# Delta rule: products of the four heads ordered by form, with a semaphore of its own for the state's product

**Profile.** How to read it: one execution, slowest core, us unless ns; L and a number is a source line. 1 busy time by engine, 2 the same in 40 slices (tenths; PEclk the granted TensorE clock), 3 DMA queues, 4 the chain that set the end, 5 groups by cost and what they waited for, 6 DMA issues and landing times.

```text
span 2489.0 us, 36045 instructions
## 1 busy us (share of the span) xinstructions
PE 2262.7 (91%) x12408; PEld 1702.1 (68%) x12409; DVE 1522.0 (61%) x2157; ACT 987.0 (40%) x1420; POOL 523.8 (21%) x528
## 2 busy tenths in 40 slices
PE   6979999979999978999997999999999999999992
PEld 2634444566766743678655888888888888888882
DVE  1159999955465547533973676657556755646655
ACT  2241112222122122331223676556556755645643
POOL 0000000022122100000002343333434433333340
PEclk8999999978798769999998999999999999999996
DMA  7010000000000022230534898879878887878964
GB/s 259 1 68 0 34 34 34 1 1 1 1 1 1 1 85 102 102 135 5 203 144 145 284 313 286 278 225 336 241 225 286 280 289 229 279 206 252 304 162 159
DMA packets 121842, 372.83 MB, mean 150 GB/s; under 512 B 16435, under 2 KB 22702, under 8 KB 121774
## 3 DMA queue, kind: packets, MB, share of 16 engines
q1 hardware_dynamic: 90462, 279.09, 29.7%
q0 software_dynamic: 30160, 88.64, 16.9%
q10 hardware_dynamic: 1152, 4.19, 0.4%
HBM read 321.01 MB, written 71.83 MB: 158 GB/s over the span
## 4 chain that ended last, share of the span: by engine, by line
PE 74%; DMA 11%; DVE 6%; issue 3%; ACT 3%; POOL 2%; ACTq 1%; POOLq 0%; SPq 0%; DVEq 0%; PEldq 0%
PE psum L942 66%; DMA arena<-xn_tokens,idx_now 10%; PE psum L1389 4%; POOL arena L543 2%; DMA arena<-in_ada_w_dram 1%; PE psum L1099 1%; PE psum L1404 1%; DVE arena L1557 1%; PE psum L1249 1%; DVE m L1556 1%; DVE arena L1647 1%; ACT wh L618 0%; ACT arena L618 0%; DVE arena L1649 0%; ACT wh_d L618 0%
## 5 line engine op out<-in xcount | busy, mean ns | idle before, releaser
L942 PE MATMUL psum<-arena 128*128 128x128 f32 (+7 forms) x3600 | 926.2, 410 | 37.3 <-ACT arena L618 10.6
L942 PEld LDWEIGHTS psum<-arena 128*128 128x128 f32 (+3 forms) x3600 | 539.7, 193 | 410.2 <-issue 346.3
L618 ACT ACTIVATE arena<-psum 128x512 f32<-128x512 f32 (+4 forms) x367 | 239.5, 654 | 670.2 <-PE psum L942 444.8
L1913 DVE SCALAR_TENSOR_TENSOR arena<-arena,psum 128x128 f32<-128x128 f32 x204 | 70.4, 346 | 268.1 <-ACT arena L910 267.3
L1868 DVE TENSOR_TENSOR wl<-raw,wh 128x2048 fp32r<-128x2048 f32 x96 | 216.7, 2284 | 11.2 <-ACT wh L618 11.1
L602 POOL DMA_INDIRECT moe_sum<-arena,idx_out x104 | 185.7, 1786 | 148.0 <-ACT arena L618 72.3
L942 PE MATMUL psum<-wl,xT_high 128*128 128x256 f32 x1632 | 212.3, 283 | 0.0
L942 PEld LDWEIGHTS psum<-wl,xT_high 128*128 128x128 f32 x1632 | 203.2, 192 | 0.0
L597 POOL TENSOR_TENSOR idx_out<-arena,idx_zero 128x1 int32<-128x1 int32 x104 | 96.0, 923 | 419.6 <-DMA moe_sum<-arena,idx_out 419.6
L618 ACT ACTIVATE wh<-raw 128x2048 fp32r<-128x2048 f32 x96 | 180.2, 1915 | 0.0
L1556 DVE MAX8 m<-arena 128x8 f32<-128x384 f32 (+5 forms) x192 | 171.4, 893 | 5.3
(11 more groups left out here) (318 smaller groups left out, 2980.1 us busy)
## 6 DMA issues: line engine op xcount, KB each, us to landing
raw<-in_exp_w_gate_dram SPq DMA_DIRECT2D x64, 1024.0 KB, 7.4
raw<-in_exp_w_up_dram SPq DMA_DIRECT2D x64, 1024.0 KB, 9.5
raw<-in_exp_w_down_dram SPq DMA_DIRECT2D x64, 1024.0 KB, 13.3
arena<-in_ada_w_dram SPq DMA_DIRECT2D x12, 2048.0 KB, 8.0
arena<-in_w_in_dram SPq DMA_DIRECT2D x5, 2048.0 KB, 7.8
arena<-in_x_dram SPq DMA_DIRECT2D x16, 512.0 KB, 11.1
wo<-in_w_out_dram SPq DMA_DIRECT2D x2, 2048.0 KB, 11.3
x_rows<-arena SPq DMA_DIRECT2D x8, 512.0 KB, 12.6
```

The costliest lines, as they stand in the source:

```text
L618: return act.activation(out_, in_, ACT.Copy, **kw)
L942: return pe.matmul(out_, lhsT, rhs, start=first, stop=last)
L1913: stt(out=hme[:, k * P:(k + 1) * P], in0=sge[:, k * P:(k + 1) * P], scalar=tf[:, bass.ds((b0 + b) * 2 + 5, 1)], in1=bank(BGU[k])[:, P:2 * ...
```

**Old kernel.**

| what | value |
|---|---|
| median of 3 runs (lowest, highest) | 2472.2 us (2457.45, 2476.32) |
| profiled execution: its own time, its span | 2490.7 us, 2489.0 us |
| granted TensorE clock, whole span | 0.943 |
| busy over the span: PE, DVE, ACT, POOL | 2262.7, 1522.0, 987.0, 523.8 us |
| delta rule, solve of tile 0 to the last state | about 510 to 904 us, PE busy 352.47 of 394 us |
| stretch 736 to 783 us | PE busy 42.05 of 47 us, granted clock 0.99 |
| stretch 642 to 671 us | PE busy 28.31 of 29 us, granted clock 0.56 |
| stretch 831 to 880 us | PE busy 47.13 of 49 us, granted clock 0.70 |
| stretch 880 to 904 us (last tile's chunks) | PE busy 19.24 of 24 us, granted clock 0.52 |

**Computes.**

```python
def step(S, inp):
    q_c, qk_c, u_c, w_c, k_c, gt = inp
    v_new = u_c - jnp.einsum("bhcd,bhde->bhce", w_c, S)
    o = jnp.einsum("bhcd,bhde->bhce", q_c, S) + jnp.einsum("bhij,bhje->bhie", qk_c, v_new)
    S = S * gt[..., None, None] + jnp.einsum("bhcd,bhce->bhde", k_c, v_new)
    return S, o
```

**Modification.**

`values` is split: its first product (solved matrix by values) goes to `solved_values`, called for chunk 0 ahead of the wait for the copy of `wT`, and for chunk 1 ahead of the wait for the state. In `values` the products with `wT` stand together, and behind them the products of `qdT` with the state, which were in `outputs` behind the wait for `vn`. In `outputs` the state's product `kd` comes first and signals the new semaphore `s_ds_full`, for which VectorE's `state` now waits; the products with `QKT` follow. In banks 7 and 3 the start mark is given once, for head 0, and the stop mark once, for the last head. The number of products is the same.

```diff
+            def solved_values(t, cc):
+                R = slice(cc * CHUNK, (cc + 1) * CHUNK)
+                for h in range(H):
+                    C = slice(h * DH + cc * CHUNK, h * DH + (cc + 1) * CHUNK)
+                    mm(bank(7)[R, HSL(h)], XT[t % 2][R, C], bv[t % 2][R, HSL(h)], h == 0, False)
+
             def values(t, cc):
...
                 for h in range(H):
                     C = slice(h * DH + cc * CHUNK, h * DH + (cc + 1) * CHUNK)
-                    mm(bank(7)[R, HSL(h)], XT[t % 2][R, C], bv[t % 2][R, HSL(h)], True, False)
-                    ins = mm(bank(7)[R, HSL(h)], wT[:, C], S_st[:, HSL(h)], False, True)
+                    ins = mm(bank(7)[R, HSL(h)], wT[:, C], S_st[:, HSL(h)], False, h == H - 1)
                 ins.then_inc(s_vn_full, 1)
+                for h in range(H):
+                    C = slice(h * DH + cc * CHUNK, h * DH + (cc + 1) * CHUNK)
+                    mm(bank(3)[R, HSL(h)], qdT[t % 2][:, C], S_st[:, HSL(h)], h == 0, False)
 
             def outputs(t, cc):
                 R = slice(cc * CHUNK, (cc + 1) * CHUNK)
                 pe.wait_ge(s_vn_ready, 2 * t + cc + 1)
                 for h in range(H):
+                    ins = mm(bank(4 + cc)[:, HSL(h)], kd[t % 2][R, HSL(h)], vn[R, HSL(h)], True, True)
+                ins.then_inc(s_ds_full, 1)
+                for h in range(H):
                     C = slice(h * DH + cc * CHUNK, h * DH + (cc + 1) * CHUNK)
-                    mm(bank(3)[R, HSL(h)], qdT[t % 2][:, C], S_st[:, HSL(h)], True, False)
-                    mm(bank(3)[R, HSL(h)], QKT[t % 2][R, C], vn[R, HSL(h)], False, True)
-                for h in range(H):
-                    ins = mm(bank(4 + cc)[:, HSL(h)], kd[t % 2][R, HSL(h)], vn[R, HSL(h)], True, True)
+                    ins = mm(bank(3)[R, HSL(h)], QKT[t % 2][R, C], vn[R, HSL(h)], False, h == H - 1)
                 ins.then_inc(s_ods_full, 1)
...
                 ins.then_inc(s_w_full, 1)
-                pe.wait_ge(s_w_ready, t + 1)
                 if more:
                     pe.wait_ge(s_dd_ready, t + 2)
+                solved_values(t, 0)
+                pe.wait_ge(s_w_ready, t + 1)
                 values(t, 0)
...
                     turn_k(t + 1, 2)
+                solved_values(t, 1)
                 values(t, 1)
...
             def state(t, cc):
-                dve.wait_ge(s_ods_full, 2 * t + cc + 1)
+                dve.wait_ge(s_ds_full, 2 * t + cc + 1)
```

More of the change, by code:

```diff
@@ L353, in build @@
         s_dx_full, s_dx_ready, s_w_full, s_w_ready, s_vn_full = (sem(n) for n in ("dx_full", "dx_ready", "w_full", "w_ready", "vn_full"))
+        s_ds_full = sem("ds_full")
         s_vn_ready, s_ods_full, s_s_ready, s_o_sq, s_oz_ready = (sem(n) for n in ("vn_ready", "ods_full", "s_ready", "o_sq", "oz_ready"))
```

**Effect.** The kernel now needs 1.4% less time.

| | kernel before | changed kernel |
|---|---|---|
| median (lowest to highest) | 2468.05 us (2457.45 to 2476.32), 4 runs | 2441.32 us (2435.88 to 2444.95), 4 runs |
| ratio, 95% interval | | 0.9862 (0.9825 to 0.9898) |
| profiled execution, span | 2490.7 us, 2489.0 us | 2444.17 us, 2442.4 us |
| granted clock of the profiled execution | 0.943 | 0.955 |

The change makes the kernel 1.0 to 1.8% faster by the interval of the ratio. The medians are 27 us apart, 1.1%; the ratio in the table, 1.4% less time, is not their quotient. 18 us were forecast. The profiled execution of the kernel before was slow for its kind (2490.7 us against a median of 2468), so its trace shows more loss than a typical run has.

The account below looks back on a forecast made before the run. Bound, by granted clock: at full clock a chain through VectorE, TensorE and GpSimd; at half clock TensorE, without gaps. Terms 6, 10 and 5 us, summed as 20, 18 taken off 2472.2 us: 2454 us, range 2436 to 2470 us.

Parts of the forecast that it names:

- term for the slow tiles: Three slower tiles: at half clock nearly all of the 4 us saved by grouped products counts, 10 us together.
- term for the full-clock tiles: Four full-clock tiles: cheaper products between state and Gram save 1.2 us per tile, up to 2 with what follows, 6 us together.
- Price of alternating forms: TensorE's chunk products: alternating 0.37 us each, grouped about 0.27; at half clock 0.62 against 0.50.
- The rival that 64-column forms would not overlap even when grouped: TensorE's chunk products: only the waits are gained, some 8 us, giving 2464 us; called weaker, no chance of its own.
- terms of 6, 10 and 5 us: Savings of four full-clock tiles, three slower tiles and the last tile, summed there to 20 us, of which 18 were taken.
- The clock: Granted clock taken as given per tile: four tiles at full clock, three slower; no saving was forecast from a higher clock.
- denser work could only bring the lower clock: Rival: two more tiles' chunk products get the lower clock, 24 us lost against 18 gained, about 2478 us; no own chance.
- Last tile: Last tile, with nothing to fill its waits: the moved products were estimated to save 5 us.

**Why the prediction was right and where it went wrong.**

The forecast was 2454 us, 18 us less, with "within 1%" as the likeliest outcome. Measured were 2441.3 us, a ratio of 0.9862 (0.9825 to 0.9898), and 0.9866 in a second measurement: over 1% faster. The sum missed on both sides. Its term for the slow tiles was too small by more than half, and its term for the full-clock tiles did not come at all, so that the total came nearer than its parts.

**The main cause.** Grouping the four heads' products by form is what made the kernel faster. With the grouping alone, every wait and semaphore as before, it took 2446.0 us (ratio 0.9915); with the products of `qdT` ahead of the wait for `vn` and a semaphore of its own for the state's product, but alternating forms, it took 2476.6 us (ratio 1.0031). The grouping works in two ways. Products get cheaper: eight in the same place, behind the same wait, took 2.10 us instead of 2.96 us. And TensorE keeps its upper clock in nearly all of the delta rule: where the kernel before has tiles of 48 and 52 us at a granted clock of 0.82 and 0.70, all tiles take 41 to 44 us at 0.92 to 0.96.

**Price of alternating forms: right.** It was read as 0.37 us against 0.27 us per product at full clock. Measured is 0.24 to 0.27 us for grouped ones. In the trace a change of form has a gap of 0.17 us ahead of the next weight load (0.33 us at half clock), and inside a run of one form these timelines show none. The Trainium skill, "TensorEngine Tiling (Array Packing)", Key Properties, says that changing the tiling mode drains TensorE; the trace agrees, with that gap. The rival that 64-column forms would not overlap even when grouped falls by the same rows. Two slips stand in the working and change nothing: at half clock its own rows give 0.53 us for a grouped product (1.78 and 0.33 us for four) and not 0.50, and its terms of 6, 10 and 5 us make 21 us and not 20.

**The clock: this step failed.** The prediction took the clock as given: three slower tiles would stay slow and save 10 us of cheaper products, and denser work could only bring the lower clock, as the way to a slower time. The opposite holds here. The three tiles lost 24.8 us in the two profiled runs, from 48.2, 51.9 and 48.2 us to 41.0, 41.0 and 41.6 us, and their clock rose from 0.82, 0.70 and 0.82 to 0.96, 0.96 and 0.92. (The profiled execution of the kernel before took 2490.7 us against a median of 2468.05 us, so a typical run gains less.) Alternating forms leave a gap at each switch, though the profile counts TensorE's matmuls as busy across it. With them the grant goes down to the lower level (1.2 of 2.4 GHz) in parts of the chunk stages, and with grouping alone it stays at 0.92 to 0.96 in all tiles but the last two (0.84). That these gaps are the reason is an inference; that the clock itself pays is shown. Eight products per tile that nobody reads, put into waits of the kernel before with all alternations left in, took it from 2481.0 to 2464.3 us (ratio 0.9946), with a mean clock of 0.956 to 0.964 against 0.943 to 0.958. The Trainium skill, "TensorE: Matmul & The Clock Gate", Part 1, puts it that the default state is throttled and that activity releases the throttle; this run agrees. A third to a half of the gain is the clock, by estimate. With twelve such products per tile in both kernels, at clocks of 0.95 to 1.00 and 0.96, the change was worth 16 us in the delta rule, of the 27 to 34 us that medians and ratio give. And runs with the same mean clock on one chip are 18 us apart at 0.957 (2456.1 and 2437.8 us) and 23 us at 0.958 (2457.8 and 2434.5 us), where the whole gain is 33 us by the ratio and 43 us by the medians.

**Full-clock tiles: right ahead of the Gram, missed behind it.** 1.2 to 2 us were forecast per tile, and the way to the product behind the Gram did get 1.9 us shorter (16.64 to 14.73 us). The whole tile gained 0.35 us (41.35 to 41.0), and over the three tiles at the upper clock nothing came of the 6 us that were forecast for four of them. TensorE now arrives early and waits 1.84 us for GpSimd's gate copy instead of 0.93, but that wait costs nothing: from the masking behind the Gram to TensorE's release the way over GpSimd takes 8.45 us, and took 8.50. The gain was given back as clock. The 24 matmuls behind the wait run at a lower clock, in 4.50 us instead of 2.96. In one tile of a second trace of the changed kernel the lower clock fell ahead of GpSimd's release, and that tile took 39.44 us, the full 1.9 us less. So this term failed by the same step, the clock taken as given.

**Last tile: the right sign, too small.** 5 us were forecast because nothing there can hide behind VectorE. With the twelve products added in both kernels, and so at nearly equal clock, the last two tiles' chunk stages with the solve between them gained 9.1 us; in the two profiled runs, where the kernel before was also at 0.66 there, 28 us (79.9 to 51.6).

**The moves.** Some products go ahead of waits, and the state's product is signalled sooner. VectorE's waits for that product fell from 50.0 us to 3.4 us over the delta rule, but grouping alone left only 14.4 us of them, and the moves with alternating forms 24.0 us. On top of the grouping the moves pay 5 us by medians and up to 13 us by ratios, a size that stays open, and those that were tried without the grouping pay nothing.

**What to carry to other kernels.**

Where small products of different shapes follow each other, order them by shape, all heads of one form and then the next; look at the weight loads in the timeline, since the gaps stand there and not in TensorE's busy share. Before a stretch at the lower clock is costed at that clock, ask what TensorE does just ahead of it: a change that keeps it streaming may give the stretch back its clock, and this can be worth nearly as much as the work saved. And when a stage gets shorter, follow the chain to the next engine that it meets, here GpSimd, and read the granted clock behind that meeting: what was won ahead of it can be lost there.

**What the runs showed of the hardware that was not expected.**

- The profile's busy share of TensorE does not tell its clock. The period from 640.18 to 692.06 us of the kernel before has PE busy 50.0 of 51.9 us and a clock of 0.70; the same work with grouped forms, busy 34.8 of 41.0 us, has 0.96. Part of that is the lower clock's own doing, as each product takes longer at it.
- What a stretch at the lower clock costs depends on where it falls. Behind GpSimd's release it cost a tile 1.6 us; ahead of it, where TensorE waits anyway, it cost nothing that shows.
- Added work can pay: 64 products of the full form, read by nobody, took 0.5% off the time of the whole kernel.
- The spread of the kernel before between executions goes with the clock: of 19 on one chip, the one at 2460.1 us had a mean clock of 0.955 and the one at 2490.5 us had 0.941. The changed kernel's runs lay within 2434 to 2448 us at 0.955 to 0.961.
